# Sums of squares as two float32r products of a high and a low part, each a step later, in place of one float32 product

## The chip, the cores and the metric

The kernel runs on one core of one Trainium2 chip. The metric is device time in microseconds (us), smaller is better; a kernel's time is the median of its runs. Engines are named as the profile names them: PE is TensorE, PEld its weight loads, ACT is ScalarE, DVE is VectorE, POOL is GpSimd, SP is SyncE.

## What is computed

Two blocks over 512 tokens of width 1024, all in float32. The first block is two hybrid layers (short convolution, a retention mixer of 4 heads, an MLP of 4096) and a norm; the second is one layer of neighbourhood attention with 16 heads of 64, 512 grid tokens and 256 context tokens, and a gated MLP of 2816. Two places of it are touched:

```python
# retention, each of 4 heads (o is seq x 4 x 256):
mu = jnp.mean(o, axis=-1, keepdims=True)
var = jnp.mean(jnp.square(o - mu), axis=-1, keepdims=True)
o = (o - mu) * lax.rsqrt(var + EPS)
# attention:
q = rms_norm(split_heads(h @ w_q), q_gain)     # sums of squares over each head's 64 dims
k = rms_norm(split_heads(h @ w_k), k_gain)
kc = rms_norm(split_heads(hc @ w_k), k_gain)   # hc: the context
```

## The kernel before, in words

Everything stays in SBUF as features x tokens, in tiles of 128 x 512. Each large product runs as three products of float32r tiles (one pass of TensorE): high x high, high x low, low x high. A float32r tile is shown as f32 among PE's rows. The weights stream through a ring of 4 slots, one block of 128 x 1024 per job: SP loads `w_raw`, ACT writes `w_hi` (a rounding copy, `ahead`, L1070), POOL writes `w_lo = w_raw - w_hi` in four pieces of 256 columns (`low`, L502), and PE's `job` waits for `w_lo_ready` and does 8 x 3 products (L567). A queue of an engine is in order; what is queued behind a wait waits with it. The order on each engine is written out by hand.

**Retention** (`attention(L, n)` on PE, once per layer, two layers). The scores of a head come in 4 units of 128 keys (u = 4h + j). For each u PE does `scores(u + 2)` and `values(u)`; between them DVE multiplies scores by a decay and splits them into `ST` (L1700, L1457, L1459). When a head's 4 units are done (`pv_done`), ACT copies and squares its two output tiles (L1226, L1227, then `o_copied`), POOL adds the two squared tiles (L520, `squares_added`), PE's `variance(h)` multiplies the sum by a matrix of ones in float32 (L659, bank 0, `var_ready`), and ACT takes the root (L1230, `dev_ready`). ACT's order is: copies and squares of head h, root of head h, copies of head h+1. `variance(h)` for h = 0, 1, 2 stands after `values(6)`, `values(10)`, `values(14)`; that of head 3 between the weight jobs `g_job(2)` and `g_job(3)`, after which PE waits for the last root before `g_job(4)` (bank 0 again). POOL's `low` of `g_job(5)` and of all later jobs is queued behind the four adds, and ACT's `w_hi` of `g_job(5)` behind the last root.

**Attention.** The heads run in 8 pairs, T = 0 to 7, software pipelined: the loop over t does the softmax of pair t in four steps p = 0 to 3, and between its pieces the projections of pair T = t + 1 (`dense(T, "q" | "v", ...)`) and of `after` = t + 2 (`dense(after, "k", ...)`). Once a projection is done, ACT's `squares` writes a raw copy and the squares (L1306, L1307), PE's `head_sums` multiplies the squares by a block-diagonal matrix of ones in float32 (L797), ACT's `head_roots` takes the root (L1312; the root and the exponential L1317 need different tables, each with an ACT_TABLE_LOAD ahead), and DVE inverts and scales (L1978, L1981). In the softmax PE transposes probabilities (`turn`, L842), ACT copies them out (`copy_turned`, L1331), PE multiplies by the values (`weigh`, L858 and L862). At p = 0 the order on PE is: `dense_ctx(T, "v")`, `head_sums(T, "q")`, `dense(T, "v", 0, 3)`. At p = 1 ACT does both `copy_turned`, then `w_hi` of the k weights of pair `after`, then two exponentials and two divides (L1323); POOL makes `w_lo` of these weights, and PE reads them in the same step, after `weigh` and `dense(T, "v", 5, 8)`. At p = 3 ACT does `copy_turned(g, 0)`, the squares of kc and k of pair `after`, then `copy_turned(g, 1)`, for which `weigh` waits.

Of the kernel before, what the change touches and what calls it, by code (L numbers as in the profile page):

```python
# [22 lines left out]
F32 = mybir.dt.float32  # L23
# [6 lines left out]
P = 128  # L30
# [147 lines left out]
def build(nc, x, ctx_in, weights, mod_weights, params, positions, decay, key_mask, rpb, block_ones, ident, out):  # L178
# [4 lines left out]
    with ctx:  # L183
# [85 lines left out]
        vt = at("vt", 94 * KB, [S])  # L269
        bias = at("bias", 192 * KB, [BIAS_SLOTS * BIAS_LEN + CTX])  # L270
# [15 lines left out]
        RET_BANKS, VAR_BANK = (4, 5, 1), 0  # L286
# [78 lines left out]
        bias_cleared = sem("bias_cleared")  # L365
        bias_ready = sem("bias_ready")
# [128 lines left out]
        def _(pool):  # L495
# [17 lines left out]
            for L in range(DEPTH):  # L513
                core = L * LAYER_JOBS + JOB_G + EARLY_G + RING - 1
                low_rounds(L * LAYER_JOBS // RING + (L == 0), core // RING)
                for n in range(core // RING * RING, core):
                    low(n, n % RING)
                for h in range(RH):
                    pool.wait_ge(o_copied, L * RH + (h + 1))
                    nc.gpsimd.tensor_tensor(Alf[:, h, :], Alf[:, h, :], Alf[:, RH + h, :],  # L520
                                            ALU.add).then_inc(squares_added, 1)
                for n in range(core, core // RING * RING + RING):
                    low(n, n % RING)
                low_rounds(core // RING + 1, (L + 1) * LAYER_JOBS // RING)
# [21 lines left out]
            pool.wait_ge(late_loaded, 16 * LATE)  # L546
            for T in range(TILES):
                n = ATT_JOB + 3 * T + 3
                low(n, n % RING)
                head_biases(2 * T)  # L550
                low(n + 1, (n + 1) % RING)
                head_biases(2 * T + 1)
                low(n + 2, (n + 2) % RING)
            low(WO_JOB + 3, 3)
# [8 lines left out]
        def _(pe):  # L563
# [61 lines left out]
            def attention(L, n):  # L625
# [29 lines left out]
                def variance(h):  # L655
                    pe.wait_ge(squares_added, L * RH + (h + 1))
                    if h:
                        pe.wait_ge(dev_ready, L * RH + h)
                    nc.tensor.matmul(ps[:, VAR_BANK, :], ones[:, :], Alf[:, h, :], start=True,  # L659
                                     stop=True).then_inc(var_ready, 1)  # L660
# [6 lines left out]
                for u in range(units):  # L667
# [3 lines left out]
                    if u % TOK == 2 and u > TOK:  # L671
                        variance(u // TOK - 1)
                pe.wait_ge(o_copied, L * RH + (RH - 1))
                g_job(2)
                variance(RH - 1)
                g_job(3)
                pe.wait_ge(dev_ready, L * RH + RH)
# [105 lines left out]
            def head_sums(T, kind):  # L783
# [13 lines left out]
                nc.tensor.matmul(dst, block_sb[:, :], src[:, :], start=True, stop=True).then_inc(sum_ready[kind], 1)  # L797
# [157 lines left out]
            for t in range(TILES):  # L955
                T, after = t + 1, t + 2
                for p in range(STEPS):
# [35 lines left out]
                    if T < TILES:  # L993
                        if p == 0:
                            dense(T, "q", 7, DT)
                            dense_ctx(T, "v")
                            head_sums(T, "q")
                            dense(T, "v", 0, 3)
                        if p == 1:
                            dense(T, "v", 5, DT)  # L1000
                        if p == 2:
                            turn_values(T, 0)
                    if after < TILES:
# [7 lines left out]
                        if p == 3:  # L1011
                            head_sums(after, "kc")
                            head_sums(after, "k")
                            dense(after, "q", 2, 5)
# [43 lines left out]
        def _(act):  # L1058
# [123 lines left out]
            for L in range(DEPTH):  # L1182
# [40 lines left out]
                for h in range(RH):  # L1223
# [6 lines left out]
                    nc.scalar.activation(root_of(h), ps[:, VAR_BANK, :], ACT.Sqrt, bias=eps[:, :],  # L1230
# [66 lines left out]
            def squares(T, kind):  # L1297
# [9 lines left out]
                nc.scalar.activation(squared[kind][:, :], src, ACT.Square).then_inc(sq_ready[kind], 1)  # L1307
# [52 lines left out]
            for t in range(TILES):  # L1360
                T, after = t + 1, t + 2
                for p in range(STEPS):
# [5 lines left out]
                    copy_turned(g, 1)  # L1368
                    if p == 1 and T < TILES:
# [10 lines left out]
                    if p == 0 and T < TILES:  # L1380
# [69 lines left out]
        def _(dve):  # L1450
# [75 lines left out]
            V.memset(eps_sq[:, :], EPS * EPS)  # L1526

# [498 lines left out]

            item_scaled(0, "kc")
# [252 lines left out]
```

## Time and profile before

| | |
|---|---|
| median of 3 runs (lowest, highest) | 2458.09 us (2457.2, 2459.9) |
| the profiled execution: its time | 2459.31 us |
| the profiled execution: its span | 2457.5 us |
| busy: PE, PEld, DVE, ACT, POOL | 2438.6, 1995.7, 1278.6, 837.7, 1374.8 us |
| share of the span: PE, PEld, DVE, ACT, POOL | 99%, 81%, 52%, 34%, 56% |
| mean granted TensorE clock | 0.999 |

The span runs from the first to the last instruction; the profiled execution's own time is 1.8 us more. A matmul's record runs on past the start of the next one, since matmuls are pipelined; what one costs is read from start to start, or from the chain that ended last. The two retention stages lie at about 95 to 145 us and 955 to 1005 us, the attention at about 1740 to 2070 us.

### The profile page before, as it was taken

What the parts mean: (1) busy time and instruction counts of PE and PEld (TensorE: products, weight loads), DVE (VectorE), ACT (ScalarE), POOL (GpSimd) and SP (SyncE); (2) the same over time, 40 slices, a digit from 0 to 9 for tenths busy, and PEclk for the clock granted to TensorE, in tenths of its full rate; (3) what the DMA queues carried; (4) which work ended last, traced back from release to release, by engine and by line L of the source; (5) the groups of instructions that cost most, each with busy time, mean ns of one, the idle gap of its engine ahead of it and who ended that gap; (6) DMA issues with size and microseconds to landing.
All of it is one profiled execution on the core that took longest, in us unless ns stands there. A gap on an engine that the chain in (4) does not pass through costs nothing.

```text
span 2457.5 us, 33059 instructions
## 1 busy us (share of the span) xinstructions
PE 2438.6 (99%) x11340; PEld 1995.7 (81%) x11340; DVE 1278.6 (52%) x1815; ACT 837.7 (34%) x1096; POOL 1374.8 (56%) x1672
## 2 busy tenths in 40 slices
PE   8999999999999999999999999999999999999999
PEld 7888888888888888888888888888777777888887
DVE  8884412355655658944123545438866665633333
ACT  5331232231111223312322321114577775422222
POOL 6556655556766655566555566656432334555554
PEclk9999999999999999999999999999999999999999
DMA  5222332343344232122332433443211112232322
GB/s 188 86 69 94 95 99 97 94 146 128 121 145 145 94 94 86 66 97 94 95 101 94 145 125 123 145 153 96 75 50 42 61 39 69 94 103 86 104 93 94
DMA packets 64455, 247.46 MB, mean 101 GB/s; under 512 B 7152, under 2 KB 9584, under 8 KB 63088
## 3 DMA queue, kind: packets, MB, share of 16 engines
q1 hardware_dynamic: 61920, 217.87, 27.7%
q10 hardware_dynamic: 2448, 28.43, 2.9%
q8 instruction: 54, 0.88, 0.1%
q14 instruction: 33, 0.27, 0.0%
HBM read 244.17 MB, written 2.10 MB: 100 GB/s over the span
## 4 chain that ended last, share of the span: by engine, by line
PE 95%; DVE 1%; ACT 1%; DMA 1%; issue 1%; POOL 1%; DVEq 0%; ACTq 0%; POOLq 0%
PE ps L567 90%; PE ps L829 1%; PE ps L842 1%; PE ps L858 1%; DMA ctx_sb<-context 1%; POOL w_lo L502 1%; PE ps L797 1%; ACT prob L1317 0%; PE ps L862 0%; PE ps L734 0%; PE ps L659 0%; DVE sq_q L1978 0%; PE ps L812 0%; DMA X<-x 0%; DVE ctx_sum L1815 0%
## 5 line engine op out<-in xcount | busy, mean ns | idle before, releaser
L502 POOL TENSOR_TENSOR w_lo<-w_raw,w_hi 128x256 fp32r<-128x256 f32 x1608 | 1328.8, 858 | 988.9 <-ACT w_hi L1070 855.7
L567 PE MATMUL ps<-H_hi,w_hi 128*128 128x512 f32 x1936 | 767.4, 396 | 0.0
L567 PE MATMUL ps<-H_hi,w_lo 128*128 128x512 f32 x1936 | 754.1, 390 | 0.0
L567 PE MATMUL ps<-H_lo,w_hi 128*128 128x512 f32 x1936 | 753.8, 389 | 0.0
L1070 ACT ACTIVATE w_hi<-w_raw 128x1024 fp32r<-128x1024 f32 x399 | 420.3, 1056 | 888.6 <-PE ps L567 858.6
L567 PEld LDWEIGHTS ps<-H_hi,w_hi 128*128 128x128 f32 x1936 | 363.6, 188 | 81.7 <-issue 8.9
L567 PEld LDWEIGHTS ps<-H_lo,w_hi 128*128 128x128 f32 x1936 | 363.7, 188 | 77.6 <-issue 4.8
L567 PEld LDWEIGHTS ps<-H_hi,w_lo 128*128 128x128 f32 x1936 | 363.4, 188 | 76.4
L567 PE MATMUL ps<-A_lo,w_hi 128*128 128x512 f32 x552 | 214.8, 389 | 0.0
L567 PE MATMUL ps<-A_hi,w_hi 128*128 128x512 f32 x496 | 193.0, 389 | 0.0
L567 PE MATMUL ps<-A_hi,w_lo 128*128 128x512 f32 x496 | 193.0, 389 | 0.0
L1492 DVE TENSOR_TENSOR X<-X,ps 128x512 f32<-128x512 f32 x80 | 55.0, 688 | 206.0 <-PE ps L567 205.7
L567 PE MATMUL ps<-C_hi,w_hi 128*128 128x512 f32 x400 | 156.9, 392 | 0.0
L567 PE MATMUL ps<-C_lo,w_hi 128*128 128x512 f32 x400 | 156.1, 390 | 0.0
L567 PE MATMUL ps<-C_hi,w_lo 128*128 128x512 f32 x400 | 156.1, 390 | 0.0
L567 PEld LDWEIGHTS ps<-A_lo,w_hi 128*128 128x128 f32 x552 | 103.7, 188 | 20.9
L567 PEld LDWEIGHTS ps<-A_hi,w_hi 128*128 128x128 f32 x496 | 93.1, 188 | 19.6 <-DVE A_lo L1459 0.2
L567 PEld LDWEIGHTS ps<-A_hi,w_lo 128*128 128x128 f32 x496 | 93.1, 188 | 19.4
L1824 DVE TENSOR_TENSOR E<-ps,rstd 128x512 f32<-128x512 f32 x64 | 44.2, 690 | 110.0 <-PE ps L567 109.1
L567 PE MATMUL ps<-B_hi,w_hi 128*128 128x512 f32 x248 | 97.6, 394 | 0.0
L567 PE MATMUL ps<-B_hi,w_lo 128*128 128x512 f32 x248 | 96.6, 389 | 0.0
L567 PEld LDWEIGHTS ps<-C_lo,w_hi 128*128 128x128 f32 x400 | 75.4, 188 | 16.1 <-issue 0.5
(276 smaller groups left out, 2929.1 us busy)
## 6 DMA issues: line engine op xcount, KB each, us to landing
w_raw<-weights SPq DMA_DIRECT2D x404, 512.0 KB, 3.5
mod_w<-mod_weights ACTq DMA_DIRECT2D x8, 3072.0 KB, 12.7
X<-x SPq DMA_DIRECT2D x4, 512.0 KB, 7.5
out<-X SPq DMA_DIRECT2D x8, 256.0 KB, 2.0
toeplitz<-biases SPq DMA_DIRECT2D x14, 128.0 KB, 2.0
decay_sb<-decay ACTq DMA_DIRECT2D x1, 1024.0 KB, 6.9
ctx_sb<-context ACTq DMA_DIRECT2D x1, 1024.0 KB, 16.3
mask_sb<-key_mask ACTq DMA_DIRECT2D x1, 320.0 KB, 2.7
```

The lines of the kernel that those rows point to most:

```text
L502: last = nc.gpsimd.tensor_tensor(lo[:, c:c + LOW_COLS], w_raw[:, q, c:c + LOW_COLS], hi[:, c:c + LOW_COLS].bitcast(F32), ALU.subtract)
L567: mm = nc.tensor.matmul(dst, w[l], xs[r], start=start and a == 0, stop=stop and a == 2)
L797: nc.tensor.matmul(dst, block_sb[:, :], src[:, :], start=True, stop=True).then_inc(sum_ready[kind], 1)
L829: mm = nc.tensor.matmul(ps[:, SCORE_BANKS[head], :], (q_hi, q_lo)[l][rows, T % 2, i * P:(i + 1) * P], (k_hi, k_lo)[r][rows, first:first + ...
L842: mm = nc.tensor.transpose(ps[:, TURN_BANK, c * P:(c + 1) * P], prob[:, head, at_col:at_col + P], ident_sb[:, :])
L858: nc.tensor.matmul(ps[cols[head], OUT_BANK, o0:o0 + 2 * P], v_sb[:, T % 2, tile, cols[head]], pt[:, head, c, :, :].rearrange("p t n -> p ( ...
L1070: nc.scalar.activation(w_hi[:, s, :], w_raw[:, s, :], ACT.Copy).then_inc(w_hi_ready, 1)
L1492: V.tensor_tensor(X[:, m, :], X[:, m, :], ps[:, q, :], ALU.add).then_inc(bank_free, 1)
L1824: V.tensor_tensor(E[:, q % 2, :], ps[:, q, :], rstd[:, :], ALU.mult).then_inc(bank_free, 1)
```

## The change

In the retention, POOL makes of the summed squares a float32r high part and a float32r rest, and PE multiplies both by ones in float32r. `variance(0)` to `variance(2)` move to after `values(7)`, `values(11)`, `values(15)`; `variance(3)` moves to after `g_job(3)`, into bank 4, and the wait for the last root ahead of `g_job(4)` goes. In the attention ACT squares a second time into a float32r tile, POOL subtracts it from the float32 squares, and PE does two float32r products; this holds for k from T = 2 and for q from T = 3 (6 and 5 sums), kc stays. `head_sums(T, "q")` moves to after `dense(T, "v", 0, 3)`, `head_sums(after, "k")` to after `dense(after, "q", 2, 5)`, and ACT's `head_roots(T, "q")` from the end of p = 0 to p = 1, behind `copy_turned(g, 1)`. The new tiles lie where `early` rows, `wo_hi` and `wo_lo` are at other times.

```diff
@@ allocations @@
+        FIRST_SPLIT = {"kc": TILES, "k": 2, "q": 3}
-        RET_BANKS, VAR_BANK = (4, 5, 1), 0
+        RET_BANKS, VAR_BANKS = (4, 5, 1), (0, 0, 0, 4)
@@ POOL, retention @@
                 for h in range(RH):
                     pool.wait_ge(o_copied, L * RH + (h + 1))
-                    nc.gpsimd.tensor_tensor(Alf[:, h, :], Alf[:, h, :], Alf[:, RH + h, :],
-                                            ALU.add).then_inc(squares_added, 1)
+                    nc.gpsimd.tensor_tensor(Alf[:, h, :], Alf[:, h, :], Alf[:, RH + h, :], ALU.add)
+                    if h:
+                        pool.wait_ge(var_ready, L * RH + h)
+                    pool.drain()
+                    nc.gpsimd.tensor_copy(spread_hi[:, :], Alf[:, h, :])
+                    pool.drain()
+                    nc.gpsimd.tensor_tensor(spread_lo[:, :], Alf[:, h, :], spread_hi[:, :].bitcast(F32),
+                                            ALU.subtract).then_inc(squares_added, 1)
@@ POOL, attention @@
+            def low_square(T, kind):
+                pool.wait_ge(sq_ready[kind], T + 1)
+                nc.gpsimd.tensor_tensor(square_lo[kind][:, :], {"k": sq_k, "q": sq_q}[kind][:, :],
+                                        square_hi[kind][:, :].bitcast(F32), ALU.subtract).then_inc(square_low[kind], 1)
             for T in range(TILES):
                 n = ATT_JOB + 3 * T + 3
+                if T >= FIRST_SPLIT["q"]:
+                    low_square(T, "q")
                 low(n, n % RING)
                 head_biases(2 * T)
                 low(n + 1, (n + 1) % RING)
                 head_biases(2 * T + 1)
                 low(n + 2, (n + 2) % RING)
+                if FIRST_SPLIT["k"] <= T + 1 < TILES:
+                    low_square(T + 1, "k")
@@ PE, retention @@
                 def variance(h):
+                    if h == 0 and L == 0:
+                        pe.wait_ge(ones_copied, 1)
                     pe.wait_ge(squares_added, L * RH + (h + 1))
                     if h:
                         pe.wait_ge(dev_ready, L * RH + h)
-                    nc.tensor.matmul(ps[:, VAR_BANK, :], ones[:, :], Alf[:, h, :], start=True,
+                    nc.tensor.matmul(ps[:, VAR_BANKS[h], :], ones_r[:, :], spread_hi[:, :], start=True, stop=False)
+                    nc.tensor.matmul(ps[:, VAR_BANKS[h], :], ones_r[:, :], spread_lo[:, :], start=False,
                                      stop=True).then_inc(var_ready, 1)
...
-                    if u % TOK == 2 and u > TOK:
+                    if u % TOK == 3 and u > TOK:
                         variance(u // TOK - 1)
                 pe.wait_ge(o_copied, L * RH + (RH - 1))
                 g_job(2)
+                g_job(3)
                 variance(RH - 1)
-                g_job(3)
-                pe.wait_ge(dev_ready, L * RH + RH)
@@ PE, attention: head_sums @@
-                nc.tensor.matmul(dst, block_sb[:, :], src[:, :], start=True, stop=True).then_inc(sum_ready[kind], 1)
+                if T < FIRST_SPLIT[kind]:
+                    nc.tensor.matmul(dst, block_sb[:, :], src[:, :], start=True, stop=True).then_inc(sum_ready[kind], 1)
+                else:
+                    pe.wait_ge(block_copied, 1)
+                    nc.tensor.matmul(dst, block_r[:, :], square_hi[kind][:, :], start=True, stop=False)
+                    pe.wait_ge(square_low[kind], T - FIRST_SPLIT[kind] + 1)
+                    nc.tensor.matmul(dst, block_r[:, :], square_lo[kind][:, :], start=False,
+                                     stop=True).then_inc(sum_ready[kind], 1)
@@ PE, attention loop @@
-                            head_sums(T, "q")
+                            if T < FIRST_SPLIT["q"]:
+                                head_sums(T, "q")
                             dense(T, "v", 0, 3)
+                            if T >= FIRST_SPLIT["q"]:
+                                head_sums(T, "q")
...
                             head_sums(after, "kc")
+                            dense(after, "q", 2, 5)
                             head_sums(after, "k")
-                            dense(after, "q", 2, 5)
@@ ACT @@
-                    nc.scalar.activation(root_of(h), ps[:, VAR_BANK, :], ACT.Sqrt, bias=eps[:, :],
+                    nc.scalar.activation(root_of(h), ps[:, VAR_BANKS[h], :], ACT.Sqrt, bias=eps[:, :],
...
-                nc.scalar.activation(squared[kind][:, :], src, ACT.Square).then_inc(sq_ready[kind], 1)
+                square = nc.scalar.activation(squared[kind][:, :], src, ACT.Square)
+                if T >= FIRST_SPLIT[kind]:
+                    square = nc.scalar.activation(square_hi[kind][:, :], src, ACT.Square)
+                square.then_inc(sq_ready[kind], 1)
...
                     copy_turned(g, 1)
+                    if p == 1 and FIRST_SPLIT["q"] <= T < TILES:
+                        head_roots(T, "q")
                     if p == 1 and T < TILES:
...
-                    if p == 0 and T < TILES:
+                    if p == 0 and T < FIRST_SPLIT["q"]:
                         head_roots(T, "q")
@@ DVE, at the start and ahead of the attention @@
+            fence()
+            V.tensor_copy(ones_r[:, :], ones[:, :]).then_inc(ones_copied, 1)
...
+            dve.wait_ge(late_loaded, 16 * LATE)
+            V.tensor_copy(block_r[:, :], block_sb[:, :]).then_inc(block_copied, 1)
```

## Rows read from the trace of the kernel before

**Rows 1.** The page: busy time of PE, and the chain that ended last by engine.
```profile
PE 2438.6 (99%) x11340; PEld 1995.7 (81%) x11340; DVE 1278.6 (52%) x1815; ACT 837.7 (34%) x1096; POOL 1374.8 (56%) x1672
...
PE 95%; DVE 1%; ACT 1%; DMA 1%; issue 1%; POOL 1%; DVEq 0%; ACTq 0%; POOLq 0%
```

**Rows 2.** The chain in order of time, retention of layer 0: start, us, what.
```profile
123.08 0.86 PE ps L659 x2
...
129.67 0.86 PE ps L659 x2
```

**Rows 3.** Timeline of PE: start, us, engine, line, operation; retention, then attention T = 3.
```profile
122.92 1.02 PE L659 MATMUL ps<-A_lo_f,ones 128*128 128x512 f32 x2
...
124.92 0.33 PE L567 MATMUL ps<-A_hi 128*128 128x256 f32 x1
...
136.87 0.45 PE L567 MATMUL ps<-H_hi,w_hi 128*128 128x512 f32 x1
...
1872.69 0.39 PE L567 MATMUL ps<-H_hi,w_lo 128*128 128x512 f32 x1
1872.92 0.39 PE L567 MATMUL ps<-H_hi,w_hi 128*128 128x512 f32 x1
```

**Rows 4.** Timeline of POOL, retention.
```profile
120.41 1.35 POOL L520 TENSOR_TENSOR A_lo_f<-A_lo_f 128x512 f32<-128x512 f32 x1 [8.54 <-ACT A_lo_f L1227]
127.26 1.40 POOL L520 TENSOR_TENSOR A_lo_f<-A_lo_f 128x512 f32<-128x512 f32 x1 [5.50 <-ACT A_lo_f L1227]
...
145.16 9.40 POOL L502 TENSOR_TENSOR w_lo<-w_raw,w_hi 128x256 fp32r<-128x256 f32 x12 [4.33 <-ACT w_hi L1070]
```

**Rows 5.** Timeline of ACT, retention: the root of head 0, then head 1.
```profile
123.98 0.69 ACT L1230 ACTIVATE A_lo_f<-ps,eps 128x512 f32<-128x512 f32 x1 [2.34 <-PE ps L659]
125.12 0.60 ACT L1226 ACTIVATE C_lo_f<-ps 128x512 f32<-128x512 f32 x1 [0.45 <-PE ps L567]
...
143.45 0.69 ACT L1230 ACTIVATE A_lo_f<-ps,eps 128x512 f32<-128x512 f32 x1 [4.31 <-PE ps L659]
144.03 1.05 ACT L1070 ACTIVATE w_hi<-w_raw 128x1024 fp32r<-128x1024 f32 x1
```

**Rows 6.** Timeline of DVE, retention, beside POOL's first two adds and between them.
```profile
120.69 1.35 DVE L1459 TENSOR_TENSOR ST<-st_tmp,ST 128x256 fp32r<-128x256 f32 x1
...
122.32 0.23 DVE L1457 CAST ST<-st_tmp 128x128 fp32r<-128x128 f32 x1
...
127.09 0.42 DVE L1459 TENSOR_TENSOR ST<-st_tmp,ST 128x256 fp32r<-128x256 f32 x1
...
127.79 0.95 DVE L1457 CAST ST<-st_tmp 128x128 fp32r<-128x128 f32 x1
```

**Rows 7.** Timeline of ACT, attention, T = 3, end of p = 0 and p = 1.
```profile
1863.45 1.28 ACT L1312 ACT_TABLE_LOAD   x1
1864.75 0.69 ACT L1312 ACTIVATE sq_q<-ps,eps 128x512 f32<-128x512 f32 x1
...
1867.78 0.60 ACT L1331 ACTIVATE pt<-ps 128x512 f32<-128x512 f32 x1 [1.24 <-PE ps L842]
1868.27 1.05 ACT L1070 ACTIVATE w_hi<-w_raw 128x1024 fp32r<-128x1024 f32 x1
```

**Rows 8.** Timeline of POOL, attention, T = 3, p = 1.
```profile
1869.40 2.82 POOL L502 TENSOR_TENSOR w_lo<-w_raw,w_hi 128x256 fp32r<-128x256 f32 x4 [20.14 <-DVE stat L1996]
```

**Rows 9.** Attention, p = 3: ACT's squares of k and the copy behind; PE's `weigh`.
```profile
1886.14 0.63 ACT L1307 ACTIVATE sq_k<-ps 128x512 f32<-128x512 f32 x1
1886.62 0.64 ACT L1331 ACTIVATE pt<-ps 128x512 f32<-128x512 f32 x1
...
1887.32 1.52 PE L858 MATMUL ps<-pt,v_sb 128*64 128x256 f32 x12
```

**Rows 10.** Timeline of DVE, attention, T = 7: the last inverse and what follows.
```profile
2022.11 0.16 DVE L2004 RECIPROCAL stat<-stat 128x1 f32<-128x1 f32 x1 [0.54 <-ACT prob L1317]
2023.05 0.69 DVE L2010 COPY vt<-ps 128x512 f32<-128x512 f32 x1 [0.77 <-PE ps L567]
```

More of the change, by code:

```diff
@@ L269, in build @@
         vt = at("vt", 94 * KB, [S])
+        square_hi = {"k": at("k_square_hi", 212 * KB, [S], F32R), "q": at("q_square_hi", 216 * KB, [S], F32R)}
+        square_lo = {"k": at("k_square_lo", 214 * KB, [S], F32R), "q": at("q_square_lo", 218 * KB, [S], F32R)}
+        block_r = at("block_r", 220 * KB + 512, [P], F32R)
+        ones_r = at("ones_r", 221 * KB + 512, [P], F32R)
+        spread_hi = at("spread_hi", 216 * KB, [S], F32R)
+        spread_lo = at("spread_lo", 218 * KB, [S], F32R)
+        FIRST_SPLIT = {"kc": TILES, "k": 2, "q": 3}
         bias = at("bias", 192 * KB, [BIAS_SLOTS * BIAS_LEN + CTX])
@@ L365, in build @@
         bias_cleared = sem("bias_cleared")
+        square_low = {kind: sem(f"square_{kind}_low") for kind in ("k", "q")}
+        block_copied = sem("block_copied")
+        ones_copied = sem("ones_copied")
         bias_ready = sem("bias_ready")
```

## The prediction, made before the changed kernel was run

> **What bounds the kernel now.** The page comes first: PE is busy 99% of the span, and the chain that ended last runs over PE for 95% [rows 1]. So every microsecond of PE time that goes is worth up to a microsecond, and every wait that PE takes on costs one in full: nothing later catches up. Next, what the edited products cost, from the chain and PE's timeline; then, in the timelines of ACT, POOL and DVE, how long ahead of PE each operand is ready, because the change buys cheaper products with more work there.
>
> **What is saved.** A float32 product of 128x512 holds PE for 0.86 us on the chain [rows 2]. A float32r product starts 0.23 us after the one before (1872.92 - 1872.69) [rows 3]. Two of them take 0.46, so each replaced sum saves 0.40. There are 8 in the retention (4 heads, 2 layers), 6 for k and 5 for q: 19 x 0.40 = 7.6 us.
>
> **Retention, what is added.** POOL does three operations per head instead of one. The add takes 1.35 [rows 4]. The rest (subtract, same shape, also two inputs) I take at 1.35 too. The copy is not in the trace. Its ends are 0.78 (a 256-column subtract, 9.40 / 12, which reads as many elements as a one-input copy of 512) and 1.35 (the add, which reads twice as many) [rows 4]; I take the first, which matches in what is read. Two drains, 0.1 each, and 0.3 of waiting for DVE are estimates, since DVE and POOL visibly block each other (below). Together 1.35 + 0.78 + 1.35 + 0.2 + 0.3 = 3.98.
> Head 0: POOL starts at 120.41 [rows 4], so the parts are there at 124.4. PE would reach the moved product when `values(7)` ends: 124.92 [rows 3] less the 0.86 no longer in front, 124.06. A wait of 0.3.
> Heads 1 and 2: moving the product past `values(4h+7)` puts it at the moment at which ACT may start on the next head, and ACT's root stands ahead of those copies in its queue. Follow the ring from one variance to the next. Start of product to start of root: 123.98 - 122.92, 1.06, less the 0.40 saved, 0.66 [rows 3, 5]. Root to the next instruction 0.58 (144.03 - 143.45) [rows 5]. Four copies and squares up to POOL's start 2.14 (127.26 - 125.12) [rows 4, 5]. POOL 3.98. About 0.05 to PE. Sum 7.4 us per head. PE alone needs 6.59 (129.67 - 123.08) less 0.40, 6.2 [rows 2], and less for the last head, whose scores run out. So PE waits: the third product starts at 124.4 + 2 x 7.4 = 139.2 and ends at 139.7, where `g_job(2)` started at 136.87 before [rows 3]. That is +2.8 per layer, with the savings of heads 0 to 2 in it. Head 3 has two weight jobs (some 11 us) as cover and saves 0.40. Net +2.4 per layer, **+4.8** for both. Ends: with the shortest copy, no port waits and no drains the ring is 6.9, the third product ends at 138.3, net +1.1 per layer; with 1.35 for the copy and 0.9 of port waits POOL takes 5.15, the ring 8.6, the third product ends at 143.2, net +5.9. So +2.2 to +11.8.
> Behind it: ACT's `w_hi` for `g_job(5)` waits for the last root, now one job later. From the product to the root 0.66, root 0.58, `w_hi` 1.05 + 0.07, POOL 9.40 / 3 = 3.13: 5.5 after the product starts [rows 4, 5]; PE needs it after 0.46 + one job of 24 x 0.23, 5.9. Covered by 0.4, cost nothing; if POOL is slower by over that, a few tenths per layer.
>
> **Attention, k.** The second square is one more ACT step of 0.48 (1886.62 - 1886.14), ahead of `copy_turned(g, 1)`. That copy ends at 1887.26 and `weigh` starts at 1887.32 [rows 9]: no cover. PE waits 0.48 longer, 6 times: +2.9, against 2.4 saved, **+0.5**. Ends: nothing hidden, +0.5; half a tenth of slack each, +0.2. POOL's subtract (1.35) and the sum itself have the whole of `dense(after, "q", 2, 5)`, 2 us, ahead of them.
>
> **Attention, q.** The product is covered by nine others. But the root moves to p = 1, behind the second `copy_turned` and ahead of `w_hi` of the next pair's k weights. ACT's queue there had the copy at 1867.78 and `w_hi` at 1868.27. The root brings its table load 1.28 + 0.02, and 0.58: 1.88 later. POOL made `w_lo` at 1869.40 to 1872.22 [rows 8], and PE's first product with it starts at 1872.92 [rows 3], 0.70 of cover. So PE waits 1.88 - 0.70 = 1.18 us, for T = 3 to 6, where `dense(after, "k")` follows: 4.7. The number of loads stays; what it bought at p = 0 (the place it left [rows 7]) PE did not wait for. The exponentials, queued behind, are late by the same 1.88, about what PE now is. For T = 7 no k follows; what is late is DVE: its last inverse ends at 2022.27, the copy of v starts at 2023.05 [rows 10]; 1.88 less 0.78 of idle, +1.1, goes through to the next step's probabilities. q: 4.7 + 1.1 = 5.8, less 5 x 0.40: **+3.8**. Ends: if the load is placed so that ACT's idle 1.24 [rows 7] hides it, the delay is 0.6 and the term -2.0; with the exponentials not absorbed, +6.
> The Trainium skill (ScalarE: Activation LUTs, "What ACT_TABLE_LOAD costs") says a switch of tables takes about 2.66 us with a drain. Here the root starts 0.02 after a load of 1.28, so the trace disagrees. With 2.66 the q term would be some 7 us larger.
> The extra copies of ones and block ones, on DVE before either is needed, cost nothing; behind them DVE has waits for the inputs anyway.
>
> **Sum.** 4.8 + 0.5 + 3.8 = +9.1 us. The profiled execution took 2459.31, so 2468.4 by its own time; it is 1.2 above the median of 2458.09, so the forecast in medians is **2467.2**.
>
> **Rivals.**
> (A) The cover is enough: one step later gives PE room, my rings overlap in a way I don't see, and only the products change: -7.6, 2450.5. It decides at two points: three POOL operations within 6.2 - 3.43 = 2.8 us, and `w_hi` late by under 0.70. For it: PE's waits in the trace are nearly none. Against: add and subtract alone are 2.7. 9%.
> (B) ACT's load is hidden or q's root costs less than its cover: the q term is -2.0, and the rest as above: +3.3, 2461.4. Against: each load in the trace starts only when ACT has finished what stands ahead of it [rows 7]. 15%.
> (C) The port. Where POOL adds, DVE's 128-column cast takes 0.95 instead of 0.23 and its 256-column subtract 1.35 instead of 0.42 [rows 6]: it stands until POOL ends. With two more POOL operations a head DVE loses 0.7 to 0.9 each, 1.6, and DVE's period of some 6.3 per head (PE's, in step with it) becomes 7.9 and passes the ring's 7.4. Twice 0.5 per layer: +2.0, 2469.2; with both effects adding, 2473. 20%. The Trainium skill (SBUF — State Buffer, "SBUF: two separate sides") calls it an exclusive lock held for a whole instruction, which also hits a DVE operation with two SBUF inputs. By that rule, the trace agrees.
> (D) The float32r products run no faster here: waits without savings, 2475. Against: all of L567 runs at 0.23. 2%.
> The forecast as written: 54%.
>
> **How the numbers follow.** About 0.2%, 4.9 us, is what a measurement can tell from no change. Forecast, C and D are slower, less their low tails (the retention at its low end gives 2464.6, still slower): 0.74 after taking a little off for mistakes in a walk. B is within 0.2%, with a mixture of A and a smaller retention term (say -7.6 in the attention's share and +2.2 in the other): 0.17. Faster is A: 0.09. The range of 8 in 10 reaches from B's lower side, 2459, to C with both effects, 2474.
>
> **What would show it.** Right: PE idle ahead of L659's successor, released by POOL, some 2 us for head 1 and 2, in each layer; 1.2 us ahead of an L567 product by POOL's `w_lo` in four cycles of the attention, whose period grows from 37.5 to about 38.3; each new sum two records 0.23 apart; the last four g jobs with no gap. Wrong: variance products spaced 6.2 in the retention, or a load hidden in ACT's idle time at p = 1. If the total is under 2455, the rings were mis-read.

## The result, and the profile after

| | before | after |
|---|---|---|
| median (lowest, highest), runs | 2458.24 (2457.2, 2460.2), 5 | 2469.54 (2469.01, 2471.31), 5 |
| profiled execution: time, span | 2459.31, 2457.5 | 2471.23, 2469.4 |

The ratio is 1.0047 (95% interval 1.0035 to 1.0058): 11.3 us slower in medians, 11.9 by the profiled executions. The forecast was +9.1, with a range of 2459 to 2474: the direction and the range hold. The runs below show that the reason given for its larger half, the retention, doesn't hold; that this half came out at its forecast size is luck.

The page after, PE's busy row and the chain that ended last; they answer to [rows 1]:

```profile
PE 2436.9 (99%) x11340; PEld 1997.5 (81%) x11340; DVE 1293.3 (52%) x1817; ACT 842.1 (34%) x1107; POOL 1410.8 (57%) x1699
...
PE 51%; POOL 24%; issue 18%; ACT 3%; DVE 2%; DMA 1%; POOLq 1%; DVEq 0%; SPq 0%; ACTq 0%
```

PE is busy 1.7 us less in a span 11.9 longer: what came is nearly all idle time. The chain that ended last now runs over POOL for 24%, of which `w_lo` (L512) has 23%, though PE waits for `w_lo` only 5.2 us in all; so the costs are read from the waits and from the start times below, not from the shares of the chain. The view of waits, PE, kernel after (waited for: us in total, times, longest):

```profile
PE ps L593 <- POOL w_lo L512: 5.2, 5, 1.2
PE ps L593 <- DVE ST L1502: 3.1, 4, 1.0
PE ps L893 <- ACT pt L1372: 2.9, 6, 0.5
...
PE ps L877 <- ACT prob L1364: 1.7, 1, 1.7
PE ps L687 <- POOL spread_lo L536: 1.5, 4, 0.4
```

The same view of the kernel before:

```profile
PE ps L567 <- POOL w_lo L502: 0.5, 1, 0.5
...
PE ps L842 <- ACT prob L1323: 0.5, 1, 0.5
```

New are four waits for `w_lo` (4.7 us together), six for the turned copy (2.9), one longer wait for the probabilities at T = 7 (`prob`, 1.7 instead of 0.5), and in the retention 3.1 for DVE's `ST` and 1.5 for POOL's parts. The wait for `ST` stood only in rival C of the forecast, and it is the larger of the two in the retention.

**Where the time lies.** For each kernel, this is how much later one and the same PE product starts than in the kernel before, at six places (times of the kernel before, us); a positive number means later. The last three columns are taken at the edges of the stages and can differ by some hundredths from differences of the others. A star marks a stage in which the kernel named shows a phase at half clock that the kernel before hasn't; it costs about 1.7 us where PE has full work in it. one_product has one more at 1770, ahead of the column of 1790.

| kernel | 50 | 200 | 1200 | 1790 | 2070 | 2440 | layer 0 | layer 1 | attention |
|---|---|---|---|---|---|---|---|---|---|
| after | 0.37 | 2.80 | 5.19 | 5.07 | 10.25 | 11.93 | +2.43 | +2.38 | +5.18 |
| ret_fp32 | 0.07 | 0.06 | 0.02 | -0.83 | 4.37 | 4.62 | -0.01 | -0.02 | +5.20 |
| att_fp32 | 0.69 | 3.11 | 5.47 | 4.33 | 4.28 | 4.48 | +2.42 | +2.37 | -0.05 |
| ring_open | -0.29 | 2.10 | 4.51 | 4.28 | 11.14 | 11.19 | +2.39 | +2.42 | +6.86* |
| hi_on_act | -0.56 | 3.01 | 6.56 | 6.43 | 13.12 | 13.31 | +3.57* | +3.54* | +6.69* |
| both_open | 0.31 | 2.30 | 4.30 | 3.45 | 8.57 | 8.70 | +1.99 | +1.99 | +5.12 |
| pool_idle_work | -0.54 | 2.20 | 4.91 | 5.09 | 5.02 | 6.65 | +2.74 | +2.71 | -0.07 |
| ret_one | -0.10 | -0.75 | -1.39 | -2.23 | -0.82 | 0.85 | -0.65 | -0.64 | +1.41* |
| q_root_late | -0.46 | 3.54 | 5.91 | 6.53 | 6.15 | 6.38 | +4.00* | +2.39 | -0.38* |
| k_square_late | -1.05 | 1.37 | 5.38 | 4.53 | 7.34 | 9.01 | +2.42 | +4.02* | +2.81 |
| last_head | 0.09 | -0.33 | -0.76 | -0.40 | -4.70 | -3.09 | -0.42 | -0.40 | -4.30 |
| att_best | -0.74 | -0.74 | -0.75 | -1.06 | -3.75 | -3.53 | 0.00 | -0.01 | -2.69* |
| one_product | -0.66 | -1.32 | -1.90 | -2.50 | -8.83 | -7.19 | -0.66 | -0.59 | -6.33 |

The row of the changed kernel has 4.8 in the retentions, 5.2 in the attention, and 1.7 between 2070 and 2440, which is the clock (last section). The first column is start-up. In the drift between 1200 and 1790 PE's wait for DVE's `ctx_sum` plays a part (0.9 us before, 0.5 after); the rest of it wasn't followed up.

### The profile page after: what moved, and what is told of

Same layout as the page of the kernel before. It is cut to its first block, busy times and chain, and to the rows that moved or that the text cites. A ratio compares the mean times of both kernels' runs of the same rounds, so it can differ in the third digit from the quotient of the medians.

```text
span 2469.4 us, 33115 instructions
## 1 busy us (share of the span) xinstructions
PE 2436.9 (99%) x11340; PEld 1997.5 (81%) x11340; DVE 1293.3 (52%) x1817; ACT 842.1 (34%) x1107; POOL 1410.8 (57%) x1699
## 4 chain that ended last, share of the span: by engine, by line
PE 51%; POOL 24%; issue 18%; ACT 3%; DVE 2%; DMA 1%; POOLq 1%; DVEq 0%; SPq 0%; ACTq 0%
PE ps L593 48%; POOL w_lo L512 23%; PE ps L877 1%; ACT prob L1358 1%; DMA ctx_sb<-context 1%; PE ps L864 1%; PE ps L893 0%; POOLq L533 0%; POOL spread_lo L536 0%; DMA w_raw<-weights 0%; DVE sq_q L2023 0%; ACT pt L1372 0%; PE ps L826 0%; ACT L1358 0%; PE ps L847 0%
## 5 line engine op out<-in xcount | busy, mean ns | idle before, releaser
L512 POOL TENSOR_TENSOR w_lo<-w_raw,w_hi 128x256 fp32r<-128x256 f32 x1608 | 1335.9, 862 | 909.0 <-ACT w_hi L1108 878.2
```

What stands on the lines that cost most here:

```text
L512: last = nc.gpsimd.tensor_tensor(lo[:, c:c + LOW_COLS], w_raw[:, q, c:c + LOW_COLS], hi[:, c:c + LOW_COLS].bitcast(F32), ALU.subtract)
```

## The experiments

Each kernel was timed in 5 rounds beside the kernel before, of which a batch has 17 to 27 runs (the last batch 9); the ratios are to those runs. The changed kernel was timed in a batch of its own, so what is said "below the change" goes across batches. The theory at the start was: the ring over ACT, POOL and PE costs the retention 2.4 us per layer, two late ACT operations cost the attention its part.

**1 and 2. One half each.** ret_fp32 takes the retention back, att_fp32 the attention:

```diff
# ret_fp32: POOL, PE and the order of the retention as before
-                    if u % TOK == 3 and u > TOK:
+                    if u % TOK == 2 and u > TOK:
# att_fp32
-        FIRST_SPLIT = {"kc": TILES, "k": 2, "q": 3}
+        FIRST_SPLIT = {"kc": TILES, "k": TILES, "q": TILES}
```

> The changed kernel with the retention as it was (float32 sum, old positions), the attention as changed. Theory (retention costs 2.4 us per layer, attention 5.1): 4.8 us less than the changed kernel, so about 6.5 above the kernel before, PE's product times through both retention stages as before. Rival (the attention costs all of it, retention neutral): no change against the changed kernel, 11.3 above before.

> The changed kernel with all sums of the attention in float32 at their old places, the retention as changed. Theory: 5 us less than the changed kernel, about 5 to 6 above the kernel before, attention cycles of 37.5 us again. If the two parts are independent, the excess of this run and that of ret_fp32 add up to the 11.3 of the changed kernel; if they interact, they do not.

Measured: ret_fp32 2464.87 (ratio 1.0024, 1.0015 to 1.0033), att_fp32 2464.92 (1.0026, 1.0017 to 1.0035); before 2458.48. By the table the two halves are independent: the retention's offset is 0.0 in the one, the attention's -0.05 in the other, and each other half keeps its size to 0.05 us. The excesses of the medians add up to 12.8, 1.5 more than the whole; where these 1.5 come from isn't shown.

**3. q's root later.**

```diff
-                    if p == 1 and FIRST_SPLIT["q"] <= T < TILES:
-                        head_roots(T, "q")          # behind copy_turned(g, 1)
+                    if p == 1 and FIRST_SPLIT["q"] <= T < TILES:
+                        head_roots(T, "q")          # behind the divides, end of p = 1
```

> The changed kernel with one thing moved: ACT takes q's root at p = 1 behind the two divides, so that its table load stands in front of neither the k weights nor the exponentials. Theory (the root's place ahead of w_hi makes POOL's w_lo late, 1.3 us in four cycles, and the probabilities 1.5 us late at T = 7): PE's waits for w_lo in the attention are gone, 5 to 7 us less than the changed kernel, cycles of 37.3 instead of 38.5. Rival (POOL is late because of its own two subtracts): w_lo still late by a microsecond, under 1 us gained. Rival (the root is now late for DVE, which inverts it): a wait of up to 1 us comes back at p = 2 in each cycle, 1 to 3 us gained.

Measured 2463.25 (1.0018, 1.0009 to 1.0027), 6.3 below the change. PE's waits for `w_lo` are back at 0.5 us in all, and the attention falls from +5.2 to -0.4 with a phase at half clock of 1.6 in it, so by about 7.2. The term was priced at 5.8 before its savings. Timeline of ACT, POOL and PE in the changed kernel, T = 3, p = 1; answers to [rows 3, 7, 8]:

```profile
1873.08 1.28 ACT L1353 ACT_TABLE_LOAD   x1
1874.38 0.69 ACT L1353 ACTIVATE sq_q<-ps,eps 128x512 f32<-128x512 f32 x1
...
1876.09 2.79 POOL L512 TENSOR_TENSOR w_lo<-w_raw,w_hi 128x256 fp32r<-128x256 f32 x4 [6.81 <-ACT w_hi L1108]
...
1878.94 0.50 PE L593 MATMUL ps<-H_hi,w_hi 128*128 128x512 f32 x1 [1.18 <-POOL w_lo L512]
1879.28 0.40 PE L593 MATMUL ps<-H_lo,w_hi 128*128 128x512 f32 x1
...
1917.42 0.50 PE L593 MATMUL ps<-H_hi,w_hi 128*128 128x512 f32 x1 [1.17 <-POOL w_lo L512]
```

The idle time is 1.18, to the hundredth what was forecast. But a wait costs more than its idle time: the record ahead of it (0.39) runs 0.16 beyond the 0.23 at which the next product would have started, and the product behind it takes 0.34 to the next start. So 1.18 + 0.16 + 0.11 = 1.45, which is by how much the offset steps here. The period is 1917.42 - 1878.94 = 38.48, forecast 38.3; before it is 37.49.

**4. k's second square later**, behind `copy_turned(g, 1)`, with the semaphore for POOL and PE on it (`squares` leaves it out for k):

```diff
+                    if p == 3 and FIRST_SPLIT["k"] <= after < TILES:
+                        nc.scalar.activation(square_hi["k"][:, :], projected(after, "k")[0],
+                                             ACT.Square).then_inc(sq_ready["k"], 1)
```

> The changed kernel with one thing moved: the second square of k stands behind copy_turned(g, 1) at p = 3 instead of ahead of it. Theory (that 0.48 us goes straight into weigh's wait): 6 x 0.48 = 2.9 us less, PE's idle ahead of the first weigh product (2.9 us in 6 cases) gone. Rival (PE would wait there anyway): under 0.5 us.

Measured 2469.67 (1.0042, 1.0029 to 1.0056): no gain in the median. In its trace the six waits of L893 are gone and the attention is at +2.81 instead of +5.18, 2.4 less, but its profiled execution has a phase at half clock in the second retention (1001.64 to 1005.05). PE's wait for q's first squares is longer, 2.16 instead of 1.79, which is why 2.4 is gained and not the 2.9 expected. So the expected gain is missing in the median and plain in the trace; that phases at half clock hide it in the other four executions as well is likely, but not shown. In experiment 6, with the same edit, the six waits are gone too.

**5. The ring opened.** What then made the retention cost 2.4? On ACT the copies of head h+1 go ahead of the root of head h:

```diff
-                    act.wait_ge(var_ready, L * RH + (h + 1))
-                    nc.scalar.activation(root_of(h), ...)
+                    for done in range(max(h - 1, 0), h + 1 if h == RH - 1 else h):
+                        act.wait_ge(var_ready, L * RH + (done + 1))
+                        nc.scalar.activation(root_of(done), ...)
```

> The changed kernel with one edit on ACT: in the retention the copies and squares of head h+1 stand ahead of the root of head h, so the root (0.58 us) is off the way from one variance to the next. Theory 'the ring sets the spacing' (0.66 to the root, 0.58 root, 2.14 copies, POOL's three operations): the spacing of the variance products falls from 7.1-7.2 towards PE's own 6.2-6.6, the net cost per layer falls from +2.4 to about +1.2, and the time is about 2 us below the changed kernel. Rival 'the port': DVE, blocked by POOL's three operations, has no idle time between heads and sets when PE may overwrite its banks; then the spacing stays at 7.1, the offset per layer stays at about +2.3, and the time is within 0.5 us of the changed kernel. The offset of PE against the kernel before, behind each layer's g jobs, decides, the median less so.

Measured 2470.48 (1.0047, 1.0033 to 1.0061): nothing gained, +2.39 and +2.42 per layer. Timeline of PE in ring_open, the products of heads 0 to 2 and its two waits ahead of the last:

```profile
124.59 0.44 PE L687 MATMUL ps<-spread_hi,ones_r 128*128 128x512 f32 x1
...
131.76 0.45 PE L687 MATMUL ps<-spread_hi,ones_r 128*128 128x512 f32 x1
...
136.60 0.50 PE L593 MATMUL ps<-ST,V_hi 128*128 128x256 f32 x2 [0.66 <-DVE ST L1503]
...
138.19 0.44 PE L593 MATMUL ps<-ST,V_hi 128*128 128x128 f32 x2 [0.61 <-DVE ST L1503]
...
138.91 0.45 PE L687 MATMUL ps<-spread_hi,ones_r 128*128 128x512 f32 x1
```

Spacings 7.17 and 7.15, with no wait for POOL's parts left; PE waits for DVE. DVE's reciprocal behind the last head starts at 138.05, and by each kernel's own start (-0.29 and +0.37) 0.6 later than in the change (138.11): with the ring open, DVE is held up a little more by POOL and gives the same spacing. So the ring binds in the change, but it isn't what the retention's 2.4 rest on.

**6 to 8. Products without their operands' cost.** att_best is the changed kernel with ret_fp32, q_root_late and k_square_late together; ret_one and one_product start from the kernel before and leave out the low part of the squares, so their sums are less exact; they only measure what the product costs:

```diff
# ret_one (one_product: the same for k, kc and q)
-                    nc.gpsimd.tensor_tensor(Alf[:, h, :], Alf[:, h, :], Alf[:, RH + h, :],
+                    nc.gpsimd.tensor_tensor(A_lo[:, h, :], Alf[:, h, :], Alf[:, RH + h, :],
-                    nc.tensor.matmul(ps[:, VAR_BANK, :], ones[:, :], Alf[:, h, :], start=True,
+                    nc.tensor.matmul(ps[:, VAR_BANK, :], ones_r[:, :], A_lo[:, h, :], start=True,
```

> Retention as before (fp32 product), attention with the two-part sums, but with q's root and its table load behind the divides at p = 1 and k's second square behind the turned copy. If the two stalls (1.3 to 1.5 us four times for q, about 0.5 us six times for k) are all that the attention's change costs, then its eleven replaced sums give 0.4 to 0.5 us each: about 4 to 5 us below the kernel before, 2453 to 2455. Rival: what is moved comes back elsewhere (the later square holds up POOL's subtract and the sum; the later root holds up DVE's inverse and the next probabilities), and the time is within 1 us of the kernel before.

> Leaves out the low part of all the changed sums in the retention (one float32r product of the rounded sum of squares, no copy and no subtract on POOL, product at its old place, root at its old place); attention as before. Measures the product alone: 8 products at 0.86 become 8 at 0.23, 0.63 each, so 5.0 us below the kernel before, 2453.4. Theory 'the operands cost the retention its time': gain of 4 to 5 us in full, spacing of the products about 6.0. Rival 'the retention is held by DVE or ACT in any case, the product was beside it': gain under 2 us.

> Leaves out the low part of the squares in every sum but the first context sum: one float32r product of the rounded squares, no second square, no subtract, all roots and products at the places they have in the kernel before. 8 sums of 512 columns in the retention at 0.63 (5.0 us), the k and q sums of eight tiles at 0.63 (about 9.5) and the shorter context sums at less (1 to 2): 13 to 16 us below the kernel before, 2443 to 2446, if each product lies on the path in full. Rival 'the q and kc sums wait for ACT in any case': only k's and the retention's count, 8 to 10 us below. Either shows what the two-part form gives away to operands and waits.

Measured, before 2459.24: att_best 2455.67 (0.9988, 0.9979 to 0.9997), ret_one 2457.96 (0.9994, 0.9985 to 1.0003), one_product 2452.11 (0.997, 0.9958 to 0.9981). att_best is faster than both kernels, by 3.6 us than the kernel before in its batch. ret_one is the miss that settles the question: 8 products are 0.63 cheaper each, yet a layer gains 0.65 instead of 2.5. Timeline of PE, ret_one:

```profile
129.36 0.40 PE L668 MATMUL ps<-A_lo,ones_r 128*128 128x512 f32 x1
...
135.08 0.50 PE L574 MATMUL ps<-ST,V_hi 128*128 128x256 f32 x2 [0.76 <-DVE ST L1468]
...
135.90 0.40 PE L668 MATMUL ps<-A_lo,ones_r 128*128 128x512 f32 x1
```

PE is done early and waits for `ST`. The DVE timeline of the kernel before has no idle time there: from 116.42 on, each record begins within about 0.1 of the end of the one before. Its marks, the first product of heads 1 and 2 and the reciprocal behind the last, are 6.20 and 6.47 apart:

```profile
122.83 0.68 DVE L1700 TENSOR_TENSOR st_tmp<-ps,decay_sb 128x512 f32<-128x512 f32 x1
...
129.03 0.69 DVE L1700 TENSOR_TENSOR st_tmp<-ps,decay_sb 128x512 f32<-128x512 f32 x1
...
135.50 3.35 DVE L1706 RECIPROCAL A_lo_f<-A_lo_f 128x512 f32<-128x512 f32 x1
```

So it was DVE, not PE, that paced the retention before; the product of heads 0 to 2 lay in its shadow, and only head 3's is paid. one_product gains about the same 0.6 to 0.7 per layer and, in the attention's steady cycles, 1.2, nearly 2 x 0.63. Its trace is 7.2 ahead in place of 13 to 16: heads 0 to 2 save nothing, at the ends of the attention loop PE waits longer (1.8 instead of 0.4 us for `v_sb`, 2.4 instead of 1.7 for q's first squares), and the stretch at half clock in the last stage is the longer one, which takes back 1.6.

**9. POOL's work without anyone waiting for it.** In the kernel before, behind the add of heads 0 to 2:

```diff
+                    if h < RH - 1:
+                        pool.drain()
+                        nc.gpsimd.tensor_copy(idle_hi[:, :], rope[:, 0, :])
+                        pool.drain()
+                        nc.gpsimd.tensor_tensor(idle_lo[:, :], rope[:, 0, :], idle_hi[:, :].bitcast(F32), ALU.subtract)
```

> The kernel before, with two POOL operations that nobody waits for behind the add of heads 0 to 2 in the retention: a 128x512 copy and a 128x512 subtract, from a table that is read only, into free memory. Products, order and roots as before. Theory 'the port': DVE paces the retention without a gap and stands while POOL works, so the copy and the subtract cost DVE what they cost it in the changed kernel, some 0.7 us a head more, and PE's offset against the kernel before grows by 2 to 3 us per layer, 4 to 6 us in all, about 2463 to 2464. Rival 'the ring': only what stands between one variance and the next counts, and these two operations do not: 0, at most 0.3 us per layer.

Measured 2465.02 (1.0027, 1.0016 to 1.0039), 6.1 above before; +2.74 and +2.71 per layer in the trace, where the ring theory had 0. That is about what the change costs a layer ahead of head 3's saving, 2.8. Timeline of POOL in head 1, then of DVE in heads 0 and 1, pool_idle_work:

```profile
126.73 1.36 POOL L522 TENSOR_TENSOR A_lo_f<-A_lo_f 128x512 f32<-128x512 f32 x1 [3.33 <-ACT A_lo_f L1234]
128.24 0.61 POOL L526 CAST idle_hi<-rope 128x512 fp32r<-128x512 f32 x1
128.99 1.28 POOL L528 TENSOR_TENSOR idle_lo<-rope,idle_hi 128x512 fp32r<-128x512 f32 x1
```

```profile
122.14 1.40 DVE L1466 TENSOR_TENSOR ST<-st_tmp,ST 128x128 fp32r<-128x128 f32 x1
...
127.35 0.88 DVE L1464 CAST ST<-st_tmp 128x256 fp32r<-128x256 f32 x1
128.31 0.81 DVE L1466 TENSOR_TENSOR ST<-st_tmp,ST 128x256 fp32r<-128x256 f32 x1
129.05 0.28 DVE L1707 TENSOR_TENSOR st_tmp<-ps,decay_sb 128x128 f32<-128x128 f32 x1
129.40 0.95 DVE L1464 CAST ST<-st_tmp 128x128 fp32r<-128x128 f32 x1
```

Where POOL is still, the cast of 256 columns, the subtract and the cast of 128 columns take 0.29, 0.42 and 0.23 (the last two in [rows 6]). Each ends 0.08 to 0.27 after a POOL operation does (126.73 + 1.36 = 128.09, 128.85, 130.27), and the product that reads PSUM (0.28) passes at its own speed. The three POOL operations cost DVE 0.59 + 0.39 + 0.72 = 1.7 us in this head.

**10. A POOL operation less.** ACT makes the high part of the changed kernel's sums:

```diff
# POOL
-                    nc.gpsimd.tensor_copy(spread_hi[:, :], Alf[:, h, :])
+                    pool.wait_ge(hi_copied, L * RH + (h + 1))
# ACT, ahead of the root
+                    act.wait_ge(halves_added, L * RH + (h + 1))
+                    nc.scalar.activation(spread_hi[:, :], Alf[:, h, :], ACT.Copy).then_inc(hi_copied, 1)
```

> The changed kernel with the high part of the retention's sums copied by ACT instead of POOL (ACT waits for POOL's add, POOL's subtract waits for the copy). Theory 'the port': one POOL operation of 0.62 less per head stands against DVE; spacing 7.1-7.2 falls to 6.8-6.9, 1 us less per layer, 2 us in all, 2467 to 2468. Rival 'the ring': the copy stays in the ring with two semaphores more around it, the spacing stays or grows by 0.2.

Measured 2468.67 (1.0042, 1.0029 to 1.0056). Its products start at 124.16, 131.21 and 138.15, spacings 7.05 and 6.94: 0.15 less than in the change, not 0.3, and PE waits 0.31 and 0.67 us for POOL's parts again. Both its retentions have a phase at half clock, which in q_root_late costs the first one 1.6 (4.00 against 2.43); less that, its +3.57 is +2.0, an estimate, so a layer gains some 0.4, not 1. As the ring could have taken over here, one run more:

**11. Both open**: hi_on_act with the root of head h behind the copies of head h+1.

> The changed kernel with both edits of the retention at once: ACT makes the high part instead of POOL, and the copies of head h+1 stand ahead of the root of head h. Each edit alone changed the spacing of the variance products by 0.1 us or less. Theory 'two limits of one length' (the ring over ACT and POOL, and DVE standing while POOL works, both 7.1 us): only with both eased does the spacing fall, to DVE's 5.5 us of work plus what two POOL operations cost it, 6.6 to 6.9; PE's offset per layer is 1.0 to 1.5 us less, 2 to 3 us in all, about 2467. Rival 'DVE alone sets it, and one POOL operation fewer is worth nothing because each operation costs DVE by where it falls': spacing 7.1, offset as in the changed kernel.

Measured 2469.30 (1.0041, 1.0027 to 1.0055). Timeline of PE, both_open:

```profile
125.02 0.44 PE L686 MATMUL ps<-spread_hi,ones_r 128*128 128x512 f32 x1
...
132.09 0.45 PE L686 MATMUL ps<-spread_hi,ones_r 128*128 128x512 f32 x1
...
138.39 0.44 PE L592 MATMUL ps<-ST,V_hi 128*128 128x128 f32 x2 [0.85 <-DVE ST L1507]
...
139.12 0.44 PE L686 MATMUL ps<-spread_hi,ones_r 128*128 128x512 f32 x1
```

Spacings 7.07 and 7.03, all waits for DVE: the rival's answer, not 6.6 to 6.9. In its DVE timeline the two POOL operations of head 1 cost 0.60 and 1.02, 1.6 in all:

```profile
128.05 0.89 DVE L1505 CAST ST<-st_tmp 128x256 fp32r<-128x256 f32 x1
...
130.01 1.31 DVE L1507 TENSOR_TENSOR ST<-st_tmp,ST 128x128 fp32r<-128x128 f32 x1
```

That is as much as three do in pool_idle_work, where the copy in the middle took 0.39 of the 1.7. So the cost doesn't follow the number of POOL operations, but which DVE operations run into one, and how early in it. The 0.4 per layer that both_open does gain is PE's wait for POOL's parts behind the last head, where DVE has nothing left; hi_on_act gains about as much.

**12. The version that keeps the paying sums.** att_best plus the two-part product for head 3 alone:

```diff
+                    if h < RH - 1:
+                        nc.tensor.matmul(ps[:, VAR_BANKS[h], :], ones[:, :], Alf[:, h, :], start=True,
+                                         stop=True).then_inc(var_ready, 1)
+                        return
```

> The attention's version with both stalls removed, and in the retention the two-part product for the last head alone, behind the third g job; heads 0 to 2 with the fp32 product and one POOL operation. If DVE paces heads 0 to 2 and nothing paces head 3 but PE, this keeps the last head's saving of 0.40 per layer and pays none of the retention's cost: 0.8 us below the same kernel without it (2455.67), 2454.9, and about 4.5 below the kernel before. Rival: the extra POOL work of head 3 delays the split of the next weights or DVE's last steps, and the 0.8 is not seen.

Measured 2454.93 (0.9986, 0.9977 to 0.9995): 4.0 below before and 14.6 below the change, with -0.42 and -0.40 per layer and -4.30 in the attention: 0.93 in each steady cycle for its two sums, less 0.4 once, as PE waits 2.16 for q's first squares instead of 1.74. Against att_best's 2455.67 its median alone shows nothing (lowest and highest overlap); the offsets show the 0.4 twice. The head's two products stand without a wait, 0.22 apart. Timeline of PE, last_head:

```profile
147.90 0.39 PE L693 MATMUL ps<-spread_hi,ones_r 128*128 128x512 f32 x1
148.12 0.39 PE L694 MATMUL ps<-spread_lo,ones_r 128*128 128x512 f32 x1
```

## Why the prediction was right, and where it wasn't

**What is saved** held per product (forecast 0.40; by the offsets 0.40 to 0.42 for head 3, 0.42 for k, 0.50 for q), but not its count: 13 of 19 sums, those of the attention and of head 3, save anything; heads 0 to 2 save nothing, as ret_one shows.

**Retention, +2.4 per layer**: measured +2.43 and +2.38, by a mechanism that was mostly another. The step that failed is "PE alone needs 6.59 less 0.40, 6.2". 6.59 was DVE's pace (6.20 and 6.47 between its marks), with PE in step and busy to the record, which "PE is busy 99%" hid. From there the ring of 7.4 was taken for the one limit. It was also a little long: POOL's three operations, with the copy at 0.62 instead of 0.78, take 3.5 to 3.7 where the estimate had 3.98, and the third product starts 7.09 after the second. DVE's period under three POOL operations, 7.10 in the last head, happens to be of the same length, and that is the luck in this term. Timeline of POOL, kernel after, head 1:

```profile
128.66 1.54 POOL L530 TENSOR_TENSOR A_lo_f<-A_lo_f 128x512 f32<-128x512 f32 x1 [4.36 <-ACT A_lo_f L1265]
130.34 0.61 POOL L534 CAST spread_hi<-A_lo_f 128x512 fp32r<-128x512 f32 x1
131.09 1.27 POOL L536 TENSOR_TENSOR spread_lo<-A_lo_f,spread_hi 128x512 fp32r<-128x512 f32 x1
```

Timeline of DVE, kernel after: the blocked subtract and the marks; answers to [rows 6]:

```profile
123.04 1.42 DVE L1502 TENSOR_TENSOR ST<-st_tmp,ST 128x128 fp32r<-128x128 f32 x1
124.38 0.68 DVE L1745 TENSOR_TENSOR st_tmp<-ps,decay_sb 128x512 f32<-128x512 f32 x1
...
129.33 0.95 DVE L1500 CAST ST<-st_tmp 128x128 fp32r<-128x128 f32 x1
130.36 0.73 DVE L1502 TENSOR_TENSOR ST<-st_tmp,ST 128x128 fp32r<-128x128 f32 x1
131.01 0.68 DVE L1745 TENSOR_TENSOR st_tmp<-ps,decay_sb 128x512 f32<-128x512 f32 x1
131.77 0.88 DVE L1500 CAST ST<-st_tmp 128x512 fp32r<-128x512 f32 x1
...
138.11 3.34 DVE L1751 RECIPROCAL A_lo_f<-A_lo_f 128x512 f32<-128x512 f32 x1
```

DVE's marks go from 122.83, 129.03, 135.50 before to 124.38, 131.01, 138.11: later by 1.55, 1.98 and 2.61, of which 0.37 was there from the start. There is no gap in DVE's timeline between them. That is 2.24 of the 2.83 by which `g_job(2)` is late (140.07 against 136.87, less 0.37); 0.39 more is PE's wait ahead of the last product, where the ring does bind:

```profile
132.42 0.50 PE L687 MATMUL ps<-spread_hi,ones_r 128*128 128x512 f32 x1 [0.39 <-POOL spread_lo L536]
...
138.24 0.44 PE L593 MATMUL ps<-ST,V_hi 128*128 128x128 f32 x2 [1.02 <-DVE ST L1502]
...
139.51 0.49 PE L687 MATMUL ps<-spread_hi,ones_r 128*128 128x512 f32 x1 [0.39 <-POOL spread_lo L536]
...
140.07 0.40 PE L593 MATMUL ps<-H_hi,w_hi 128*128 128x512 f32 x1
```

The forecast's own sign, "some 2 us" of PE idle behind POOL for heads 1 and 2, would have told: it is 0.39. This is rival C. It too had DVE's period before as "PE's, in step with it", with 1.6 us added; measured +0.4 and +0.6 for heads 1 and 2 and 1.2 at head 0, because the single add cost DVE 0.7 to 0.9 already. The Trainium skill (SBUF — State Buffer, "SBUF: two separate sides") says that a DVE operation with two SBUF inputs and GpSimd take the shared ports in turn, for a whole instruction. The rows above agree and pool_idle_work shows it with no data between the two: a 128x128 subtract of 0.29 takes 1.40 beside POOL's idle work of head 0. DVE's one-input cast is held too (0.95 instead of 0.23).

**w_hi for g_job(5)**, "cost nothing": the offset doesn't grow behind `g_job(4)`. Right. (The cover adds up to 5.98, not 5.9.)

**k, +0.5**: the wait is 2.9 / 6 = 0.48, as priced. Behind each `weigh` and k's sum the offset is some 0.06 higher than ahead of them, +0.3 to +0.4 in all. Right.

**q, +3.8**: this term was mis-sized. The idle time was right (1.18 four times, 1.2 for T = 7), but each wait costs 1.45 with PE's restart: 4 x 1.45 and some 1.5 for T = 7 are 7.3 instead of 5.8, and q_root_late took back about 7.2. With 5 x 0.50 saved that is +4.8. The table load was 1.28 again. The Trainium skill's 2.66 (ScalarE: Activation LUTs, "What ACT_TABLE_LOAD costs") shows nowhere here: the load starts 0.01 after the copy ahead of it ends, and the root 0.02 after the load.

**Sum**: 4.8 + 5.2 by the offsets is 10.0, forecast 9.1. The rest up to 11.9 is the start (0.37) and the clock (1.7), neither of them in the forecast. The range of 15 us was wide enough to hold these misses.

## What to carry to other kernels

An engine that is busy 99% can still be in another one's step: before a saving on it is counted, look whether the engine that feeds it runs without a gap, and count only those places where it doesn't. Work given to an engine that holds that one up costs there, not where its own results are waited for: here two POOL operations more in each of three heads made a layer 2.7 us longer, with nobody waiting for them. Fold only the sums whose operands nobody needs soon, and put the extra ACT work behind what the next weights and copies wait for: the same 11 sums cost 5.2 us in the one order and gave 4.3 in the other.

## What the runs showed of the hardware

**Behind the thin products of the last stage the granted clock is halved for a few us.** Windows of PE, kernel before, then kernel after (window, its length, PE busy with count, granted clock, DMA share, GB/s); the first window of each has the 32 products of two columns:

```profile
2086.00:2092.90 6.90, 6.73 (x44) 1.00 0.40 142
2092.90:2096.31 3.41, 3.41 (x9) 0.50 0.55 178
```

```profile
2093.00:2100.47 7.47, 7.31 (x44) 1.00 0.37 119
2100.47:2107.29 6.82, 6.82 (x19) 0.50 0.42 144
```

The clock is at half (1.2 instead of 2.4 GHz) for 3.41 or 6.82 us, though PE has full products in it: 1.7 us are lost, or 3.4. Every trace has one of the two there. It is the short one in the kernel before, ret_fp32, att_fp32, ring_open, hi_on_act, both_open, q_root_late and att_best, and the long one in the kernel after, k_square_late, pool_idle_work, ret_one, last_head and one_product. That is 1.7 of the 11.9 us between the two traces, and nothing in the runs ties it to the change.

Other such phases come and go. ret_one, att_best, ring_open, q_root_late and hi_on_act have one between 1823 and 1836, which begins right behind PE's wait for q's first squares (1.8 to 2.15 us). But last_head and k_square_late wait 2.16 there and have none, and the kernel before waits 1.74 and has none. So the wait alone doesn't bring it, and the cause stays open. Differences of 1 to 3 us between medians are therefore read from offsets in the traces.

**A POOL copy of one input takes half as long as an operation of two**: a 128x512 copy to float32r took 0.61 to 0.63, a subtract or add of the same shape 1.27 to 1.36 where DVE didn't hold it up.
